# Eight-core hybrid decoder layer on Trainium2: three of the 24 weight-pair low parts are formed by GpSimd in place of VectorE

## The chip, the cores and the metric

The kernel runs on all eight cores of one Trainium2 chip. Each core has its own 512 tokens (four blocks of 128) and one block of 128 tokens ahead of them, and the cores don't exchange anything. The metric is the device time in microseconds of the slowest core, as the median of the runs. Engines are named as in the profile: PE is TensorE's matmul, PEld its weight load, DVE is VectorE, ACT is ScalarE, POOL is GpSimd and SP is SyncE.

## The reference

One layer, D = 1024, 4096 tokens in float32. `h = rms_norm(x) * pre_g` is projected by `w_in` to `u`, `v` (gelu), `z_a` (silu), `q`, `k`, `v` of attention and `z_b` (silu).

```
A:  vn = layer_norm(v);  mixed = tril(w_s) @ vn (per chunk of 128, 8 groups) + b_s
    y_a = u * mixed * silu(z_a)
B:  softmax over the last 128 keys with a relative bias and a sink, 8 heads, 2 kv heads
    y_b = attention * silu(z_b)
out = x + rms_norm(concat(y_a, y_b) @ w_out) * post_g
```

## The kernel before, in words

Each float32 matrix product is made of three products in fp32r: an operand is split into a high part (a copy to fp32r) and a low part (the operand less its high part), and PE multiplies high by high, high by low and low by high (`products`, L418). For the weights ACT makes the high part and DVE the low part.

The projections after q, k and v work through six weight groups of 1024 x 512: VA, U, ZB, ZA and the two halves of w_out. Each group comes in four pairs of contraction tiles into one of two slots of a ring. For each pair SP issues the load (`load_pair`, L268), ACT makes the high part (`split`, L657, recorded at L648) and counts `w_hi_set`, and DVE makes the low part (`split`, L922, recorded at L924, 128 x 1024 elements) and counts `w_lo_set`. PE waits for `w_lo_set` at every second tile of a group's first unit (L487); there are four units of 24 matmuls of 512 columns for each group.

The order of the work on every engine is written out by hand. PE runs the units one after another (`project`, L472), and puts the attention steps in between them at fixed tiles (L620 to L634): score(n) at tile 8 + 22n, turn_probs(n, 0) and (n, 1) at 14 and 17 tiles after it, attend(n) at 24 after it. score(n) for n over 0 waits for the maxima of the block before it, for `p_lo_set` of 2n (the low parts of the block before it, `probs_lo`, recorded at L1029) and for `q_stacked` (`stack_q_lo`, recorded at L976). turn_probs(n, half) waits for `probs_set` (`normalise`, recorded at L1021 to L1023).

The DVE list (L1143 to L1242) runs, around the change: stack_q_lo(1), probs_lo(0, 0), probs_lo(0, 1), split(U, 2), split(U, 3), stats_v(0), stats_v(1), soft_max(1), ...; then stack_q_lo(2), split(ZB, 0), split(ZB, 1), gain_v(0), gain_v(1), soft_max(2), leave_attention(1), split(ZB, 2), normalise(2, 0), normalise(2, 1), split(ZB, 3), probs_lo(2, 0), ...; then leave_mix(3), split(ZA, 2), split(ZA, 3), leave_zb(3). soft_max ends with three operations on rows of eight: L1013 (maximum), L1014 and L1016, which counts `max_set`; ACT's exponentials(n) wait for it.

The POOL list (L398 to L411) is step_values, mask_probs(0), split_ws, mask_probs(1), bias_v(0), bias_v(1), mask_probs(2), split_v(0), split_v(1), mask_probs(3), halve_gain, four gate_b and finish_piece. mask_probs (L346) is four affine selects of 128 x 512, whose results attend(n) needs. bias_v (L383) and split_v (L389) are two-input operations of 128 x 1024 in SBUF; bias_v(n) waits for gain_v(n) of DVE (L1066).

The ACT list puts split(U, 2), split(U, 3), stack_q_hi(1), probs_hi(0, 0) behind one another, and split(ZB, 3) between leave(U, 1) and leave(U, 2).

Of the kernel before, what the change touches and what calls it, by code (L numbers as in the profile page):

```python
# [23 lines left out]
PAIRS = 4  # L24


def build(nc, x_t, x_rows, halo_mask, pre_g, w_in, ln_g, ln_b, w_spatial, b_spatial, sinks, rel_bias, w_out,
# [21 lines left out]
    with ctx:  # L49
# [129 lines left out]
        def sem(name):  # L179
            return ctx.enter_context(nc.semaphore(name))  # L180
# [24 lines left out]
            "ln_set", "vn_scaled", "vn_set", "mixed", "mix_read"))  # L205
        y_turned, yt_hi_set, yt_lo_set, y_projected, y_squared, y_gained_set, out_set = (sem(s) for s in (
            "y_turned", "yt_hi_set", "yt_lo_set", "y_projected", "y_squared", "y_gained_set", "out_set"))
        o_lo_copied = sem("o_lo_copied")
        v_stepped, v_step_hi, v_step_lo = (sem(s) for s in ("v_stepped", "v_step_hi", "v_step_lo"))
        wq_first_set, wq_first_in = sem("wq_first_set"), sem("wq_first_in")  # L210
        part_sq_set, sum_sq_set, root_set, dve_steps = (sem(s) for s in ("part_sq_set", "sum_sq_set", "root_set", "dve_steps"))
# [18 lines left out]


        SPLITS = [(g, i) for g in range(6) for i in range(PAIRS)]

        def split_count(g, i):
            return SPLITS.index((g, i)) + 1
# [78 lines left out]
        def _(pool):  # L314
# [35 lines left out]
            def step_values():  # L350

                pool.wait_ge(kv_copied, SLOTS)
                pool.tensor_tensor(v_steps, kv_tok[:, 1:SLOTS, KVW:], kv_tok[:, 0:OWN, KVW:],
                                   ALU.subtract).then_inc(v_stepped, 1)
                pool.wait_ge(v_step_hi, 1)
                pool.tensor_tensor(v_step[:, :, :, 1, :], v_steps.rearrange("p s (g d) -> p s g d", g=G),
                                   v_step[:, :, :, 0, :].bitcast(F32), ALU.subtract).then_inc(v_step_lo, 1)
# [28 lines left out]
            def split_v(pair):  # L386
# [2 lines left out]
                pool.tensor_tensor(v_lo[:, two, :], v_act[:, two, :], v_hi[:, two, :].bitcast(F32),  # L389
                                   ALU.subtract).then_inc(v_lo_set, 1)  # L390

            def gate_b(n):
                pool.wait_ge(o_read, n + 1)
                pool.wait_ge(zb_set, 1)
                pool.tensor_tensor(yb_t[:, n, :, :], yb_t[:, n, :, :], zb_t[:, :, token_slice(n)],
                                   ALU.mult).then_inc(b_gated, 1)

            step_values()  # L398
            mask_probs(0)
            split_ws()  # L400
            mask_probs(1)
            bias_v(0)
            bias_v(1)
            mask_probs(2)
            split_v(0)
            split_v(1)
            mask_probs(3)
            halve_gain()
            for n in range(OWN):
                gate_b(n)  # L410
# [3 lines left out]
        def _(pe):  # L414
# [57 lines left out]
            def project(g, t, between):  # L472
                m = OWN * g + t
                target = proj_banks[m % 2]

                if m == 0:

                    pe.wait_ge(rows_set, 2)
                elif m == 1:
                    pe.wait_ge(q_copied, 1)  # L480
                elif (m - 2) // OWN == ZB:
                    pe.wait_ge(zb_scaled, (m - 2) % OWN + 1)
                else:
                    pe.wait_ge(proj_read, m - 1 if m - 2 < OWN * ZB else m - 1 - OWN)
                for j, k in enumerate(tiles_of(g)):
                    if t == 0 and j % 2 == 0:
                        pe.wait_ge(w_lo_set, split_count(g, j // 2))  # L487
                    if g == ZB:

                        last = products(target[:, :], lambda w: ring[:, slot_of(g), k, w, t * P:(t + 1) * P],  # L490
                                        lambda part: xt[:, part, k, P:TOKENS], j == 0, j == KT - 1)
                    else:
                        last = products(target[:, :], lambda part: xt[:, part, k, token_slice(t + 1)],
                                        lambda w: ring[:, slot_of(g), k, w, :], j == 0, j == KT - 1)
                    if t == OWN - 1:
                        if j % 2 == 1:
                            last.then_inc(w_used, 1)
                    elif j == KT - 1:
                        last.then_inc(projected, 1)
                    for step in between.get((m, j), ()):  # L500
                        step()
# [92 lines left out]
            def project_y(o, between):  # L594
                t, a, e = OUT_CHUNKS[o]
                g, start = WO + a // HALF, a % HALF
                if o >= 4:

                    pe.wait_ge(y_gained_set, o - 3)
                if a == 0:  # L600
                    pe.wait_ge(yt_lo_set, 2 * t + 2)
                for j, k in enumerate(tiles_of(g)):
                    if t == 0 and j % 2 == 0:
                        pe.wait_ge(w_lo_set, split_count(g, j // 2))
                    last = products(wide[:, o % 4, 0:e - a], lambda part: yt[:, t % 2, part, k, :],
                                    lambda w: ring[:, slot_of(g), k, w, start:start + e - a], j == 0, j == KT - 1)
                    for step in between.get((o, j), ()):
                        step()
                last.then_inc(y_projected, 1)
# [275 lines left out]
        def _(dve):  # L885
# [283 lines left out]
            probs_lo(0, 0)  # L1169
            probs_lo(0, 1)  # L1170
            split(U, 2)
            split(U, 3)
            stats_v(0)
            stats_v(1)
            soft_max(1)
# [15 lines left out]
            split(ZB, 2)  # L1191
            normalise(2, 0)
            normalise(2, 1)
            split(ZB, 3)
            probs_lo(2, 0)
            probs_lo(2, 1)
            stack_q_lo(3)
# [13 lines left out]
            leave_mix(2)  # L1211
            leave_mix(3)
            split(ZA, 2)
            split(ZA, 3)
            leave_zb(3)
            leave_attention(3)
            split(WO, 0)
# [66 lines left out]
```

## Time and profile before

| | us |
|---|---|
| median of 3 runs | 211.83 (211.72 to 212.05) |
| the profiled execution's own time | 213.33 |
| its span, slowest core (core 2) | 211.3 |
| spans of the eight cores | 207.5 to 211.3 |
| PE busy | 200.4 (95%) |
| DVE busy | 140.9 (67%) |
| ACT busy | 116.3 (55%) |
| POOL busy | 49.2 (23%) |

A timeline row gives the start from the beginning of the span, the duration, the engine, the line and the operation, and the names and shapes; where several like operations stand in one row the duration is that of all of them, and a bracket gives the idle time ahead of it and what ended it. Durations overlap by some hundredths of a microsecond from one instruction to the next, as an instruction starts before the one ahead of it has left the record.

### The profile page before, as it was taken

What the parts mean: (1) busy time and instruction counts of PE and PEld (TensorE: products, weight loads), DVE (VectorE), ACT (ScalarE), POOL (GpSimd) and SP (SyncE); (2) the same over time, 40 slices, a digit from 0 to 9 for tenths busy, and PEclk for the clock granted to TensorE, in tenths of its full rate; (3) what the DMA queues carried; (4) which work ended last, traced back from release to release, by engine and by line L of the source; (5) the groups of instructions that cost most, each with busy time, mean ns of one, the idle gap of its engine ahead of it and who ended that gap; (6) DMA issues with size and microseconds to landing.
All of it is one profiled execution on the core that took longest, in us unless ns stands there. A gap on an engine that the chain in (4) does not pass through costs nothing.

```text
span 211.3 us, 2721 instructions; the slowest of 8 cores (207.5 to 211.3 us)
## 1 busy us (share of the span) xinstructions
PE 200.4 (95%) x1006; PEld 168.1 (80%) x1006; DVE 140.9 (67%) x245; ACT 116.3 (55%) x216; POOL 49.2 (23%) x47
## 2 busy tenths in 40 slices
PE   8599998999999999999999999999999999999970
PEld 6388887888888888878888788888888888888870
DVE  2378436397699999899977986939653836261423
ACT  4075248667799929994994762676413761311120
POOL 1011001050420390065415802929000000000003
PEclk9979999999999999999999999999999999999996
DMA  6999999959300481000480203793028302323202
GB/s 113 256 285 303 287 328 319 319 167 295 139 0 3 110 238 48 0 3 0 118 252 31 99 2 79 156 232 134 0 51 249 97 3 99 99 99 102 99 0 99
DMA packets 12780, 28.07 MB, mean 133 GB/s; under 512 B 1424, under 2 KB 1872, under 8 KB 12768
## 3 DMA queue, kind: packets, MB, share of 16 engines
q1 hardware_dynamic: 11760, 25.27, 40.9%
q0 software_dynamic: 720, 2.17, 3.3%
q10 hardware_dynamic: 288, 0.46, 0.7%
q8 instruction: 8, 0.13, 0.3%
q14 instruction: 4, 0.03, 0.1%
HBM read 25.28 MB, written 2.62 MB: 132 GB/s over the span
## 4 chain that ended last, share of the span: by engine, by line
PE 81%; DMA 8%; SPq 6%; DVE 1%; issue 1%; POOL 1%; ACT 1%; POOLq 0%
PE proj_a L422 21%; PE wide L422 21%; PE proj_b L422 21%; DMA wq_raw<-in_w_in 8%; PE wide L525 4%; PE pv L563 3%; PE wide L461 3%; SPq L281 3%; SPq L282 2%; PE wide L416 2%; PE pv L464 2%; PE pv L422 1%; PE pv L416 1%; PE wide L464 1%; PE proj_a L461 1%
## 5 line engine op out<-in xcount | busy, mean ns | idle before, releaser
L422 PE MATMUL wide<-ring,yt 128*128 128x512 f32 (+1 forms) x216 | 44.6, 366 | 0.0
L422 PEld LDWEIGHTS wide<-ring,yt 128*128 128x128 f32 x216 | 37.3, 189 | 6.5
L422 PE MATMUL proj_b<-ring,xt 128*128 128x512 f32 x144 | 35.3, 393 | 0.0
L422 PE MATMUL proj_a<-ring,xt 128*128 128x512 f32 x144 | 35.2, 393 | 0.0
L924 DVE TENSOR_TENSOR ring<-ring_raw,ring 128x1024 fp32r<-128x1024 f32 x24 | 29.5, 1255 | 6.7 <-ACT ring L648 6.6
L422 PEld LDWEIGHTS proj_a<-ring,xt 128*128 128x128 f32 x144 | 26.5, 188 | 5.5 <-ACT v_act L696 0.2
L422 PEld LDWEIGHTS proj_b<-ring,xt 128*128 128x128 f32 x144 | 26.6, 188 | 5.3
L648 ACT ACTIVATE ring<-ring_raw 128x1024 fp32r<-128x1024 f32 x24 | 24.9, 1054 | 9.8 <-DMA ring_raw<-in_w_out 7.5
L346 POOL TENSOR_SCALAR_AFFINE_SELECT probs_t<-probs_t 128x512 fp32r<-128x512 f32 x16 | 14.7, 938 | 38.4 <-ACT probs_t L648 37.1
L461 PE MATMUL wide<-xt,wq 128*128 128x512 f32 x72 | 21.4, 403 | 2.3 <-DVE wq L910 2.3
L777 ACT ACTIVATE squares_out<-wide 128x512 f32<-128x512 f32 (+1 forms) x9 | 4.9, 548 | 27.4 <-PE wide L422 27.4
L461 PEld LDWEIGHTS wide<-xt,wq 128*128 128x128 f32 x72 | 14.1, 196 | 5.1 <-DVE wq L910 2.8
L464 PE MATMUL pv<-wq,xt 128*128 128x256 f32 x72 | 15.9, 289 | 0.0
L369 POOL TENSOR_SCALAR y_gained<-y_gained,small 128x256 f32<-128x256 f32 x1 | 1.4, 1382 | 59.2 <-DVE small L1133 59.2
L648 ACT ACTIVATE xt<-xt_raw,gain 128x640 fp32r<-128x640 f32 x8 | 6.7, 832 | 13.6 <-DMA xt_raw<-in_x_turned 13.5
L464 PE MATMUL wide<-wq,xt 128*128 128x256 f32 x48 | 13.7, 286 | 0.0
L1104 DVE TENSOR_TENSOR y_gained<-wide,post_gain 128x512 f32<-128x512 f32 (+1 forms) x9 | 5.6, 627 | 11.6 <-ACT squares_out L777 11.6
L464 PEld LDWEIGHTS pv<-wq,xt 128*128 128x128 f32 x72 | 12.4, 196 | 1.1
L422 PE MATMUL proj_a<-xt,ring 128*128 128x512 f32 x48 | 12.7, 396 | 0.0
L728 ACT ACTIVATE probs<-probs,row 128x128 f32<-128x128 f32 x32 | 12.4, 390 | 0.0
L422 PE MATMUL proj_b<-xt,ring 128*128 128x512 f32 x48 | 11.8, 394 | 0.0
L912 DVE SCALAR_TENSOR_TENSOR xt<-xt_raw,gain,xt 128x640 fp32r<-128x640 f32 x8 | 7.1, 884 | 5.2 <-ACT xt L648 5.1
(146 smaller groups left out, 323.8 us busy)
## 6 DMA issues: line engine op xcount, KB each, us to landing
ring_raw<-in_w_in SPq DMA_DIRECT2D x16, 512.0 KB, 7.9
ring_raw<-in_w_out SPq DMA_DIRECT2D x8, 512.0 KB, 5.8
xs<-in_x_rows SPq DMA_DIRECT2D x6, 512.0 KB, 6.7
wq_raw<-in_w_in SPq DMA_DIRECT2D x7, 384.0 KB, 10.2
xt_raw<-in_x_turned SPq DMA_DIRECT2D x7, 320.0 KB, 10.4
out<-xs SPq DMA_DIRECT2D x7, 256.0 KB, 2.0
zb_t<-in_x_rows SPq DMA_DIRECT2D x2, 512.0 KB, 19.4
u_act<-in_x_rows SPq DMA_DIRECT2D x1, 512.0 KB, 20.7
```

Source lines behind the costliest of these rows:

```text
L281: sp.dma_start(xt_raw[:, 1, k, :], x_tiles[k]).then_inc(xt_in[k], 16)
L346: pool.affine_select(out=probs_t[:, 1, part, heads, :], in_=probs_t[:, 0, part, heads, :].bitcast(F32), compare_op=ALU.is_ge, fill=0.0, ba ...
L416: return pe.transpose(target, source, ident[:, :])
L422: ins = pe.matmul(target, stationary(part), moving(w), start=(first and part == 0 and w == 0), stop=(last and part == 1))
L461: pe.matmul(q_banks[j], wq[:, wq_place(k), w, j * P:(j + 1) * P], xt[:, part, k, P:TOKENS], start=start, stop=stop)
L464: last = pe.matmul(kv_banks[slot], xt[:, part, k, token_slice(slot)], wq[:, wq_place(k), w, BW:QKV], start=start and slot < 3, stop=stop a ...
L525: last = pe.matmul(wide[:, h // 2, (h % 2) * 2 * P:(h % 2 + 1) * 2 * P], q_stack[:, h, :], moving, start=(part == 0), stop=(part == 1))
L563: last = pe.matmul(pv[0:(2 - part) * HD, g, :], values, probs_t[:, s, part, GH * g:GH * g + GH, :].rearrange("p h q -> p (h q)"), start=(j ...
L648: return act.activation(target, source, ACTF.Copy, scale=scale)
L728: last = act.activation(probs[:, h, :], probs[:, h, :], ACTF.Exp, bias=neg_max[:, h:h + 1], accum_out=row_sum[:, h:h + 1])
L912: dve.scalar_tensor_tensor(out=xt[:, 1, k, :], in0=xt_raw[:, 1, k, :], scalar=gain[:, k:k + 1], in1=xt[:, 0, k, :].bitcast(F32), op0=ALU.mult,
L924: dve.tensor_tensor(ring_part(ring, g, i, 1), ring_part(ring_raw, g, i, 1), ring_part(ring, g, i, 0).bitcast(F32), ALU.subtract).then_inc( ...
```

## The change

Three calls of `split` leave the DVE list: (U, 3), (ZB, 3) and (ZA, 3), the last pair of each of three groups. POOL gets a function `split` with the same subtraction, which waits for the same `w_hi_set` and counts a semaphore of its own, `w_lo_beside`. It is called between step_values and mask_probs(0), between mask_probs(1) and bias_v(0), and between mask_probs(3) and halve_gain. PE waits for `w_lo_beside` at these three pairs; the counts of `w_lo_set` are renumbered for the 21 that DVE keeps.

```diff
--- before.py
+++ after.py
@@ -205,7 +205,7 @@
             "ln_set", "vn_scaled", "vn_set", "mixed", "mix_read"))
         y_turned, yt_hi_set, yt_lo_set, y_projected, y_squared, y_gained_set, out_set = (sem(s) for s in (
             "y_turned", "yt_hi_set", "yt_lo_set", "y_projected", "y_squared", "y_gained_set", "out_set"))
-        o_lo_copied = sem("o_lo_copied")
+        o_lo_copied, w_lo_beside = sem("o_lo_copied"), sem("w_lo_beside")
         v_stepped, v_step_hi, v_step_lo = (sem(s) for s in ("v_stepped", "v_step_hi", "v_step_lo"))
         wq_first_set, wq_first_in = sem("wq_first_set"), sem("wq_first_in")
         part_sq_set, sum_sq_set, root_set, dve_steps = (sem(s) for s in ("part_sq_set", "sum_sq_set", "root_set", "dve_steps"))
@@ -230,6 +230,9 @@
 
 
         SPLITS = [(g, i) for g in range(6) for i in range(PAIRS)]
+
+        POOL_SPLITS = [(U, PAIRS - 1), (ZB, PAIRS - 1), (ZA, PAIRS - 1)]
+        DVE_SPLITS = [s for s in SPLITS if s not in POOL_SPLITS]
 
         def split_count(g, i):
             return SPLITS.index((g, i)) + 1
@@ -389,6 +392,11 @@
                 pool.tensor_tensor(v_lo[:, two, :], v_act[:, two, :], v_hi[:, two, :].bitcast(F32),
                                    ALU.subtract).then_inc(v_lo_set, 1)
 
+            def split(g, i):
+                pool.wait_ge(w_hi_set, split_count(g, i))
+                pool.tensor_tensor(ring_part(ring, g, i, 1), ring_part(ring_raw, g, i, 1),
+                                   ring_part(ring, g, i, 0).bitcast(F32), ALU.subtract).then_inc(w_lo_beside, 1)
+
             def gate_b(n):
                 pool.wait_ge(o_read, n + 1)
                 pool.wait_ge(zb_set, 1)
@@ -396,15 +404,18 @@
                                    ALU.mult).then_inc(b_gated, 1)
 
             step_values()
+            split(U, 3)
             mask_probs(0)
             split_ws()
             mask_probs(1)
+            split(ZB, 3)
             bias_v(0)
             bias_v(1)
             mask_probs(2)
             split_v(0)
             split_v(1)
             mask_probs(3)
+            split(ZA, 3)
             halve_gain()
             for n in range(OWN):
                 gate_b(n)
@@ -484,7 +495,10 @@
                     pe.wait_ge(proj_read, m - 1 if m - 2 < OWN * ZB else m - 1 - OWN)
                 for j, k in enumerate(tiles_of(g)):
                     if t == 0 and j % 2 == 0:
-                        pe.wait_ge(w_lo_set, split_count(g, j // 2))
+                        if (g, j // 2) in POOL_SPLITS:
+                            pe.wait_ge(w_lo_beside, POOL_SPLITS.index((g, j // 2)) + 1)
+                        else:
+                            pe.wait_ge(w_lo_set, DVE_SPLITS.index((g, j // 2)) + 1)
                     if g == ZB:
 
                         last = products(target[:, :], lambda w: ring[:, slot_of(g), k, w, t * P:(t + 1) * P],
@@ -601,7 +615,7 @@
                     pe.wait_ge(yt_lo_set, 2 * t + 2)
                 for j, k in enumerate(tiles_of(g)):
                     if t == 0 and j % 2 == 0:
-                        pe.wait_ge(w_lo_set, split_count(g, j // 2))
+                        pe.wait_ge(w_lo_set, DVE_SPLITS.index((g, j // 2)) + 1)
                     last = products(wide[:, o % 4, 0:e - a], lambda part: yt[:, t % 2, part, k, :],
                                     lambda w: ring[:, slot_of(g), k, w, start:start + e - a], j == 0, j == KT - 1)
                     for step in between.get((o, j), ()):
@@ -1169,7 +1183,6 @@
             probs_lo(0, 0)
             probs_lo(0, 1)
             split(U, 2)
-            split(U, 3)
             stats_v(0)
             stats_v(1)
             soft_max(1)
@@ -1191,7 +1204,6 @@
             split(ZB, 2)
             normalise(2, 0)
             normalise(2, 1)
-            split(ZB, 3)
             probs_lo(2, 0)
             probs_lo(2, 1)
             stack_q_lo(3)
@@ -1211,7 +1223,6 @@
             leave_mix(2)
             leave_mix(3)
             split(ZA, 2)
-            split(ZA, 3)
             leave_zb(3)
             leave_attention(3)
             split(WO, 0)
```

## Rows read from the trace of the kernel before

**Rows 1.** The page: the chain that ended last, shares of the span by engine

```profile
PE 81%; DMA 8%; SPq 6%; DVE 1%; issue 1%; POOL 1%; ACT 1%; POOLq 0%
```

**Rows 2.** The timeline of PE: start us, us, engine, line, op, names, shapes, count

```profile
70.00 3.67 PE L422 MATMUL proj_a<-ring,xt 128*128 128x512 f32 x15
73.51 2.08 PE L525 MATMUL wide<-k_stack,q_stack 128*128 128x256 f32 x16
...
76.82 0.62 PE L563 MATMUL pv<-probs_t,v_prev 128*128 128x512 f32 x2
...
89.68 3.68 PE L422 MATMUL proj_b<-ring,xt 128*128 128x512 f32 x15
93.59 2.15 PE L525 MATMUL wide<-k_stack,q_stack 128*128 128x256 f32 x16 [0.23 <-DVE q_stack L976]
...
104.91 2.21 PE L422 MATMUL proj_b<-xt,ring 128*128 128x512 f32 x9
106.96 0.60 PE L416 MATMUL wide<-ident,probs 128*128 128x128 f32 x4
...
138.63 4.24 PE L422 MATMUL proj_b<-ring,xt 128*128 128x512 f32 x18
```

**Rows 3.** The timeline of DVE: L1016 in the second and in the fourth softmax

```profile
81.40 0.17 DVE L1016 TENSOR_TENSOR row<-row,neg_sink 128x8 f32<-128x8 f32 x1
...
119.34 2.32 DVE L1016 TENSOR_TENSOR row<-row,neg_sink 128x8 f32<-128x8 f32 x1
```

**Rows 4.** The timeline of POOL: the two low parts of the values

```profile
116.88 4.76 POOL L389 TENSOR_TENSOR v_lo<-v_act,v_hi 128x1024 fp32r<-128x1024 f32 x2 [3.14 <-ACT v_hi L648]
```

**Rows 5.** The timeline of DVE: the second of the two splits from 73.23, by itself

```profile
74.42 1.65 DVE L924 TENSOR_TENSOR ring<-ring_raw,ring 128x1024 fp32r<-128x1024 f32 x1
```

**Rows 6.** The timeline of POOL: the last of the first four masks, by itself

```profile
74.95 1.62 POOL L346 TENSOR_SCALAR_AFFINE_SELECT probs_t<-probs_t 128x512 fp32r<-128x512 f32 x1
```

**Rows 7.** The timeline of ACT: the high parts of pairs 2 and 3 of U

```profile
67.99 2.00 ACT L648 ACTIVATE ring<-ring_raw 128x1024 fp32r<-128x1024 f32 x2
```

**Rows 8.** The timeline of DVE, ahead of the second score

```profile
70.61 1.39 DVE L976 TENSOR_TENSOR q_stack<-q_t,q_stack 64x512 fp32r<-64x512 f32 x2 [0.34 <-ACT q_stack L648]
72.03 1.29 DVE L1029 TENSOR_TENSOR probs_t<-wide,probs_t 128x512 fp32r<-128x512 f32 x2
73.23 2.84 DVE L924 TENSOR_TENSOR ring<-ring_raw,ring 128x1024 fp32r<-128x1024 f32 x2
```

**Rows 9.** The timeline of POOL: the first four masks

```profile
71.86 0.64 POOL L346 TENSOR_SCALAR_AFFINE_SELECT probs_t<-probs_t 128x512 fp32r<-128x512 f32 x1 [9.95 <-ACT probs_t L648]
72.79 3.78 POOL L346 TENSOR_SCALAR_AFFINE_SELECT probs_t<-probs_t 128x512 fp32r<-128x512 f32 x3 [0.29 <-DVE probs_t L1029]
```

**Rows 10.** The timeline of ACT: high part of the last ZB pair, start of exponentials(2)

```profile
95.75 1.05 ACT L648 ACTIVATE ring<-ring_raw 128x1024 fp32r<-128x1024 f32 x1
...
103.19 0.21 ACT L726 ACTIVATE row<-row 128x8 f32<-128x8 f32 x1 [0.47 <-DVE row L1016]
```

**Rows 11.** The timeline of DVE, from stack_q_lo(2) to normalise(2, 0)

```profile
91.61 1.73 DVE L976 TENSOR_TENSOR q_stack<-q_t,q_stack 64x512 fp32r<-64x512 f32 x2
...
102.25 0.70 DVE L1014 SCALAR_TENSOR_TENSOR row<-row,neg_sink 128x8 f32<-128x8 f32 x1
...
106.02 0.69 DVE L1023 TENSOR_TENSOR probs<-probs,row 128x512 f32<-128x512 f32 x1
```

**Rows 12.** The timeline of POOL: the two bias additions

```profile
97.26 5.67 POOL L383 TENSOR_TENSOR v_act<-v_act,ln_bias 128x1024 f32<-128x1024 f32 x2 [3.43 <-DVE v_act L1066]
```

**Rows 13.** The timeline of POOL: halve_gain and the four gate_b

```profile
134.39 2.78 POOL L362 TENSOR_SCALAR post_gain<-post_gain 128x1024 f32<-128x1024 f32 x1
141.08 6.48 POOL L395 TENSOR_TENSOR q_t<-q_t,zb_t 128x512 f32<-128x512 f32 x4 [3.92 <-ACT zb_t L701]
```

**Rows 14.** The timeline of DVE: pairs 2 and 3 of ZA

```profile
135.74 2.35 DVE L924 TENSOR_TENSOR ring<-ring_raw,ring 128x1024 fp32r<-128x1024 f32 x2
```

**Rows 15.** The windows: stretch, its us, PE, PEld, DVE, ACT, POOL busy, PEclk, DMA

```profile
8.00:14.00 6.00, 4.90 (x19) 4.07 (x20) 4.81 (x6) 2.85 (x4) 0.00 (x0) 0.72 0.94 275
```

## The prediction

> **What bounds the kernel now.** I read the page first. PE is busy for 200.4 of 211.3 us (the table above), and the chain that ended last is PE for 81% [rows 1]. The reader is to see that from about 35 us to 205 us nothing else stands in that chain: PE works through its list, and each wait of PE in there is time of the kernel. So work taken from DVE gives nothing by itself. It counts only where PE waits for DVE, and work given to POOL counts where it makes PE wait.
>
> The timeline of PE shows where that is, if one looks at starts and not at busy time. Nine matmuls of 512 columns ahead of turn_probs(2, 0) take 2.05 us from start to start (104.91 to 106.96), 0.228 each, so fifteen are 3.41. The fifteen ahead of score(1) take 3.51, and those ahead of score(2) 3.91 [rows 2]. So PE already waits 0.10 and 0.50 us there. And what turn_probs(2, 0) waits for ends at 106.02 + 0.69 = 106.71 [rows 11], 0.25 us before it, which is as close as score(2) follows its own releaser (93.34 to 93.59). Three places in the list thus have no slack worth the name, and DVE feeds all three.
>
> **What a POOL operation does to DVE.** At 119.34 DVE starts an operation on eight elements, which takes 0.17 us in another softmax; here it takes 2.32 and ends at 121.66 [rows 3]. POOL's second low part of the values, of the form that the change adds, ends at 121.64 [rows 4]. It works the other way too: the DVE split at 74.42 ends at 76.07, and the mask that started at 74.95 takes 1.62 instead of 0.64 and ends at 76.57, 0.50 after it [rows 5, 6, 9]. So an operation of DVE with two inputs in SBUF and one of POOL that reads SBUF exclude each other; the later one ends at the end of the first plus its own time less some 0.15 us, and a queue on both sides alternates. DVE operations with one input in PSUM don't take part: the two of probs_lo from 72.03 take 1.29, beside a mask [rows 8, 9].
>
> **The change, part by part.** It removes three DVE operations of about 1.2 us each (2.35 for two [rows 14]) and adds three on POOL of 2.4 each (4.76 for two [rows 4]). POOL has the time. The question is what those 2.4 us stand in front of. PE needs the three low parts late: the U pair six tiles into its unit, beyond attend(0) at 76.82 and five tiles of 0.68 us [rows 2], so after 80.2, and the others in the same place of their groups, so the new PE waits cost nothing. No DMA issue moves on POOL, and SP's loads wait for PE's counts and shift with it.
>
> First place, (U, 3). ACT has the high part at 67.99 + 2.00 = 69.99 [rows 7]. POOL, idle since its value steps, starts 0.1 later and holds SBUF from 70.09 to 72.50. stack_q_lo(1), two operations with both inputs in SBUF, is issued at 70.61, behind it [rows 8]. The first half ends at 72.50 + 0.69 - 0.15 = 73.04 instead of about 71.31. The first mask, which started at 71.86 [rows 9], is waiting by now and goes next, to 73.04 + 0.64 - 0.15 = 73.53. The second half ends at 73.53 + 0.54 = 74.07, where it ended at 72.00. probs_lo(0, 0) and (0, 1) follow with 1.32, to 75.39 in place of 73.32. score(1) waits for both and started 0.19 after their end [rows 2, 8], so PE is **2.07 us** later. The bounds: 1.6 if the mask doesn't go between the halves, 2.1 if it does; I take the latter, since the rows alternate. The masks themselves, now until 76.57 [rows 9], end at about 77.6, and attend(0) is then due at 78.9.
>
> Between the places. DVE has a split less, but it comes 2.07 late, so against PE it is ahead by only what lies beyond ACT's exponentials, about 0.4 us. The wait of 0.50 at score(2) hangs on turn_probs(1, 1) of PE, ACT's copy, probs_lo(1, 1) and stack_q_lo(2), with 1.73 us in contention with two masks [rows 11]. Its bounds are a gain of 0.50 (all of the wait) and a loss of 0.2 (the queue taken in the other order). I take 0, as the chain starts from PE itself and DVE's lead is used up at probs_lo(1, 1).
>
> Second place, (ZB, 3), in times of before. The high part is there at 95.75 + 1.05 = 96.80 [rows 10]. bias_v(0) started at 97.26, and now stands behind the split. POOL has three operations in a row, 3 x 2.4 us, with DVE's second gain_v between or ahead of them: they end at about 105.1 in place of 97.26 + 5.67 = 102.93 [rows 12]. In the third softmax L1014 was held by the last of them until 102.95 [rows 11]. Now L1014 and L1016 both fall under the additions, and L1016 ends at about 105.2 in either order of gain_v and split. Exponentials(2) start at 105.2 instead of 103.19 [rows 10]. DVE itself is as late: leave_attention(1), split(ZB, 2), then normalise(2, 0), whose product ended at 106.71 and now ends at 108.7. turn_probs(2, 0) follows by 0.25, at 108.95 instead of 106.96: **2.0 us**. Bounds: 1.5, if L1014 and L1016 both go ahead of the second addition's end by the queue's luck, and 2.2. What is late next, ACT's copies and score(3), is late by the same 2.0, and the split taken out after normalise(2, 1) only lengthens an idle gap.
>
> Third place, (ZA, 3). POOL runs it from 134.34 to 136.8, and halve_gain, at 134.39 before, follows; even behind DVE's split it ends by 140.5, and gate_b(0), next on POOL, started at 141.08, with its silu [rows 13]. DVE's split(ZA, 2), at 135.74 [rows 14], is held until 136.75 and ends at 137.8; PE needs it two tiles beyond 138.63 [rows 2], at 140.0, and the last zb step starts no later than before, since one split is gone. Cost 0; the cover is 2.2 us for PE and 0.6 for gate_b.
>
> The page "SBUF — State Buffer" of the Trainium skill (section "SBUF: two separate sides") states the exclusion for such pairs as a rule: the second to start waits for the whole of the first. One pair here doesn't follow it: halve_gain on POOL is recorded from 134.39 for 2.78 us, and two DVE splits inside it take 2.35, no more than two undisturbed ones [rows 13, 14]. By the rule the sum is the 4.1 below; by that pair, if the new split behaved likewise, it would be the no-lock rival below.
>
> **The sum** is 2.07 + 0 + 2.0 + 0 = 4.1 us on a span of 211.3, to 215.4; the execution's own 213.33 would be 217.4. The median of the runs shown is 1.5 below that execution; the same 4.1 goes on it: 211.83 + 4.1 = **215.9 us**. The eight cores show the same order at all three places, so the slowest one moves with the rest.
>
> **Rivals.** (a) Only the first delay is real, 2.1 us: 213.9. For it, the second hangs on a longer chain, and PE being late might give DVE slack; against it, that chain starts from ACT and PE steps that are as late. (b) The first is the one that vanishes, and the second stays: 213.8. That needs stack_q_lo(1) to be issued before POOL starts, 0.5 us earlier than it is; unlikely. (c) No lock for this operation, as halve_gain suggests: DVE is only relieved, stack_q_lo(2) is ready earlier and the 0.50 at score(2) goes, 211.3. It decides at score(1): if stack_q_lo(1) is held for less than 0.5 us in all, the gain outweighs it. Against it stands the row at 119.34, on the same form of operation. (d) The pauses of 2 us lower PE's clock. In the early stretch of 8 to 14 us, where PE had been waiting for weights, the granted clock was 0.72 instead of 1.00 [rows 15], 6 x 0.28 = 1.7 us lost; PE had also just started then. One such drop gives 217.6. That the change doesn't do what it says isn't open: counts and waits match.
>
> **How the numbers follow.** Both delays 0.68 (own range 214.6 to 216.6, from the bounds 1.6 + 1.5 - 0.5 and 2.1 + 2.2 + 0.2, the lowest corner left out); (a) 0.11; (b) 0.03; (c) 0.11; (d) 0.07. The range must leave out at most 0.2: from 213.6, which takes in (a) and (b), to 217.0, below most of (d). What this kernel's measurement can tell from no change is 0.2%, 0.42 us. In (c) I give 0.07 to faster and 0.04 to the same, with 0.02 more for a small net sum: faster 0.07, same 0.06, slower 0.87.
>
> **What would show it.** Right: in the timeline of DVE stack_q_lo(1) takes about 3.5 us instead of 1.39; PE has idle times of about 2 us ahead of score(1) and of turn_probs(2, 0), and none at the third place; exponentials(2) start late by 2 us against PE; DVE's busy time falls by less than 3.6, as waiting counts as busy. Wrong: L976 at 1.39 under a POOL split, or PE without idle time while the median moves.

## The result

The changed kernel takes 217.67 us (median of 4 runs, 216.38 to 217.90), beside 211.94 for the kernel before on the same chip (211.72 to 212.75). The ratio is 1.0238, with a 95% interval of 1.0202 to 1.0275: by it the change costs 5.0 us, 0.9 more than the 4.1 of the forecast (by the two medians 5.7). On the prediction's 211.83 the ratio gives 216.9 us, inside its range of 213.6 to 217.0; the median itself lies above that range. For e5b and e9 to e12 below no ratio is given, and of e9 to e11 only some cores are read, as in nearly all executions on their chips some or all cores ran at a lowered granted clock for most of the span. The profiled execution has a span of 216.0 us on its slowest core, core 6. From the page of the profile after, the busy time by engine and the chain that ended last:

```profile
PE 202.4 (94%) x1006; PEld 169.0 (78%) x1006; DVE 142.4 (66%) x242; ACT 116.1 (54%) x216; POOL 56.2 (26%) x50
...
PE 74%; DVE 12%; ACT 8%; DMA 3%; issue 1%; POOL 1%; POOLq 0%; SPq 0%; DVEq 0%; ACTq 0%
```

POOL has 7.0 us more (56.2 instead of 49.2). DVE has three operations fewer and yet 1.5 us more (142.4 instead of 140.9): time in which it is held counts as busy. The chain, beside [rows 1], shows where: PE has 74% of it instead of 81%, and DVE 12% and ACT 8% where each had 1%. The chain now leaves PE at the new waits and runs back through DVE's and ACT's steps.

The timeline of PE after (core 6), at the places of [rows 2]:

```profile
68.47 3.67 PE L433 MATMUL proj_a<-ring,xt 128*128 128x512 f32 x15
73.97 3.45 PE L539 MATMUL wide<-k_stack,q_stack 128*128 128x256 f32 x16 [1.83 <-DVE probs_t L1043]
77.22 1.11 PE L433 MATMUL proj_a<-ring,xt 128*128 128x512 f32 x3
...
91.75 3.68 PE L433 MATMUL proj_b<-ring,xt 128*128 128x512 f32 x15
95.73 2.14 PE L539 MATMUL wide<-k_stack,q_stack 128*128 128x256 f32 x16 [0.30 <-DVE q_stack L990]
...
107.05 2.20 PE L433 MATMUL proj_b<-xt,ring 128*128 128x512 f32 x9
110.76 0.66 PE L427 MATMUL wide<-ident,probs 128*128 128x128 f32 x4 [1.51 <-DVE probs L1037]
```

Compare starts. The fifteen matmuls ahead of score(1) take 5.50 us (3.51 before), those ahead of score(2) 3.98 (3.91), the nine ahead of turn_probs(2, 0) 3.71 (2.05). So there are two new pauses, of 1.99 and 1.66 us, and nearly nothing between them. A third figure had no such place in the sum: score(1) itself, from its start to the next matmul, takes 3.25 us on this core, and 1.92 before (1.98 or 1.99 on the six cores of the change whose clock stays full). The windows of core 6 after say why (the columns are those of [rows 15]; the granted clock is the third number from the right):

```profile
66.00:72.00 6.00, 6.00 (x30) 4.65 (x28) 5.60 (x5) 5.92 (x9) 3.44 (x2) 1.00 0.30 87
72.00:75.00 3.00, 1.17 (x7) 1.06 (x7) 2.97 (x5) 0.43 (x1) 1.67 (x3) 0.89 0.77 182
75.00:78.00 3.00, 3.00 (x15) 2.86 (x14) 2.38 (x5) 0.00 (x0) 3.00 (x3) 0.54 0.43 168
78.00:81.00 3.00, 3.00 (x15) 2.23 (x14) 2.90 (x5) 0.80 (x2) 0.48 (x1) 1.00 0.51 130
```

PE is idle through most of the stretch from 72 to 75 us, then the granted clock is 0.89 and 0.54 of full speed in two windows of 3 us: for part of that time PE runs at 1.2 in place of 2.4 GHz. The loss is 3 x 0.11 + 3 x 0.46 = 1.7 us at most.

The first place, in the timelines of DVE and then of POOL after, as [rows 8, 9]:

```profile
69.10 3.45 DVE L990 TENSOR_TENSOR q_stack<-q_t,q_stack 64x512 fp32r<-64x512 f32 x2 [0.35 <-ACT q_stack L662]
72.58 1.29 DVE L1043 TENSOR_TENSOR probs_t<-wide,probs_t 128x512 fp32r<-128x512 f32 x2
```

```profile
68.56 2.41 POOL L397 TENSOR_TENSOR ring<-ring_raw,ring 128x1024 fp32r<-128x1024 f32 x1 [8.16 <-ACT ring L662]
70.92 1.09 POOL L349 TENSOR_SCALAR_AFFINE_SELECT probs_t<-probs_t 128x512 fp32r<-128x512 f32 x1
```

POOL's split starts at 68.56 and ends at 70.97; stack_q_lo(1), issued at 69.10, takes 3.45 us in place of 1.39. The first mask is recorded from 70.92 for 1.09: it goes between the two halves. score(1) starts 0.10 after probs_lo's end at 73.87.

The second place, as [rows 10 to 12], in the timelines of POOL, DVE and ACT after:

```profile
98.95 3.44 POOL L397 TENSOR_TENSOR ring<-ring_raw,ring 128x1024 fp32r<-128x1024 f32 x1 [4.03 <-ACT ring L662]
102.36 4.76 POOL L386 TENSOR_TENSOR v_act<-v_act,ln_bias 128x1024 f32<-128x1024 f32 x2
```

```profile
104.07 0.71 DVE L1028 SCALAR_TENSOR_TENSOR row<-row,neg_sink 128x8 f32<-128x8 f32 x1
104.82 2.32 DVE L1030 TENSOR_TENSOR row<-row,neg_sink 128x8 f32<-128x8 f32 x1
...
110.01 0.69 DVE L1037 TENSOR_TENSOR probs<-probs,row 128x512 f32<-128x512 f32 x1
```

```profile
107.17 0.21 ACT L740 ACTIVATE row<-row 128x8 f32<-128x8 f32 x1 [2.32 <-DVE row L1030]
```

The split takes 3.44 because DVE's second gain_v goes first, the two additions run until 107.12, L1028 (L1014 before) is held for 0.71 and L1030 (L1016 before) for 2.32, and the exponentials start at 107.17. They started 9.60 us after score(2) in before and start 11.44 after it here.

The third place, as [rows 13, 14], POOL and then DVE:

```profile
138.35 2.40 POOL L397 TENSOR_TENSOR ring<-ring_raw,ring 128x1024 fp32r<-128x1024 f32 x1
140.73 3.74 POOL L365 TENSOR_SCALAR post_gain<-post_gain 128x1024 f32<-128x1024 f32 x1
144.82 6.48 POOL L403 TENSOR_TENSOR q_t<-q_t,zb_t 128x512 f32<-128x512 f32 x4 [0.34 <-ACT zb_t L715]
```

```profile
139.72 2.11 DVE L938 TENSOR_TENSOR ring<-ring_raw,ring 128x1024 fp32r<-128x1024 f32 x1
141.76 0.68 DVE L977 TENSOR_TENSOR zb_t<-proj_a,rstd_rows 128x512 f32<-128x512 f32 x1
```

POOL has 0.34 us to spare ahead of gate_b and DVE's split is held for 0.9. PE's matmuls follow each other there as before.

### The profile page after: what moved, and what is told of

It reads as the page before. It is cut to its first block, busy times and chain, and to the rows that moved or that the text cites. A ratio compares the mean times of both kernels' runs of the same rounds, so it can differ in the third digit from the quotient of the medians.

```text
span 216.0 us, 2721 instructions; the slowest of 8 cores (212.1 to 216.0 us)
## 1 busy us (share of the span) xinstructions
PE 202.4 (94%) x1006; PEld 169.0 (78%) x1006; DVE 142.4 (66%) x242; ACT 116.1 (54%) x216; POOL 56.2 (26%) x50
## 4 chain that ended last, share of the span: by engine, by line
PE 74%; DVE 12%; ACT 8%; DMA 3%; issue 1%; POOL 1%; POOLq 0%; SPq 0%; DVEq 0%; ACTq 0%
PE wide L433 20%; PE proj_b L433 14%; PE proj_a L433 13%; PE wide L472 8%; PE pv L475 4%; DMA wq_raw<-in_w_in 3%; PE proj_a L472 3%; PE wide L539 3%; PE wide L475 3%; PE pv L577 3%; DVE q_stack L990 2%; ACT ring L662 2%; DVE ring L938 2%; ACT probs L742 1%; PE wide L427 1%; PE pv L433 1%
## 5 line engine op out<-in xcount | busy, mean ns | idle before, releaser
L938 DVE TENSOR_TENSOR ring<-ring_raw,ring 128x1024 fp32r<-128x1024 f32 x21 | 26.1, 1268 | 7.3 <-ACT ring L662 7.1
L349 POOL TENSOR_SCALAR_AFFINE_SELECT probs_t<-probs_t 128x512 fp32r<-128x512 f32 x16 | 13.7, 871 | 31.4 <-ACT probs_t L662 29.1
L742 ACT ACTIVATE probs<-probs,row 128x128 f32<-128x128 f32 x32 | 12.4, 387 | 0.0
L539 PE MATMUL wide<-k_stack,q_stack 128*128 128x256 f32 x64 | 9.8, 314 | 2.2 <-DVE probs_t L1043 1.8
L539 PEld LDWEIGHTS wide<-k_stack,q_stack 128*128 128x128 f32 x64 | 9.2, 218 | 3.5 <-issue 3.4
```

The costliest lines, as they stand in the source:

```text
L349: pool.affine_select(out=probs_t[:, 1, part, heads, :], in_=probs_t[:, 0, part, heads, :].bitcast(F32), compare_op=ALU.is_ge, fill=0.0, ba ...
L539: last = pe.matmul(wide[:, h // 2, (h % 2) * 2 * P:(h % 2 + 1) * 2 * P], q_stack[:, h, :], moving, start=(part == 0), stop=(part == 1))
L742: last = act.activation(probs[:, h, :], probs[:, h, :], ACTF.Exp, bias=neg_max[:, h:h + 1], accum_out=row_sum[:, h:h + 1])
L938: dve.tensor_tensor(ring_part(ring, g, i, 1), ring_part(ring_raw, g, i, 1), ring_part(ring, g, i, 0).bitcast(F32), ALU.subtract).then_inc( ...
```

## The experiments

One number serves for all of them: the **list time**, from the start of score(0) to the end of PE's last matmul, worked out on each core from its timeline of PE. It leaves out the start, which varies with the loads. Before it is 149.7 to 149.9 us on all eight cores, whose clock is full all that way. One core each of e1, e2, e3 and e4 (cores 4, 6, 0 and 1), at full clock too, is 0.6 to 1.3 us above the value in the table: PE waits there for ACT or DVE some 13 us behind score(0), ahead of all the places of the change, and why these cores do isn't known. The same timelines give the pauses. In the table "late" is how much longer the step from the start of the matmuls ahead took than in before; a core with a fall is one on which some attention step or stretch behind a pause runs slow.

| kernel | median | ratio (95%) | late at score(1), score(2), turn_probs(2, 0), score(3) | list time without a fall | cores with a fall |
|---|---|---|---|---|---|
| before | 211.4 to 211.9 | 1 | 0, 0, 0, 0 | 149.8 | none of 8 |
| the change | 217.67 | 1.0238 | 1.97, 0.08, 1.66, 0.12 | 153.8 | 6 and 7: 155.7, 155.6 |
| e1, U alone | 214.85 | 1.0169 (1.012 to 1.0218) | 1.97, 0.10, 0, 0.20 | 152.2 | 0: 153.7 |
| e2, ZB alone | 214.55 | 1.0151 (1.0105 to 1.0196) | 0, 0, 2.02, 0.11 | 152.0 | 0 and 2: 153.4, 153.9 |
| e3, ZA alone | 211.63 | 1.002 (0.9995 to 1.0044) | 0, 0, 0, 0 | 149.8 | none behind the change |
| e4, U in four pieces | 212.21 | 1.0036 (1.0006 to 1.0065) | 0.40, 0.10, 0, 0.20 | 150.6 | none at these places |
| e6, DVE late | 213.22 | 1.0089 (1.0054 to 1.0124) | 1.77, 0, 0, 0 | 151.7 | none of 8 |
| e7, U behind the masks | 212.06 | 1.0034 (1.0009 to 1.006) | 0, 0.10, 0, 0.20 | 150.2 | none of 8 |
| e8, queries first | 211.46 | 1.0002 (0.9969 to 1.0036) | 0, -0.33, +0.44, -0.14 | 149.8 | none of 8 |

**Each pair alone (e1, e2, e3).** The short edit, for e1; e2 and e3 keep one of the other two calls:

```diff
-        POOL_SPLITS = [(U, PAIRS - 1), (ZB, PAIRS - 1), (ZA, PAIRS - 1)]
+        POOL_SPLITS = [(U, PAIRS - 1)]
# POOL's list keeps split(U, 3); split(ZB, 3) and split(ZA, 3) are back in their places on DVE
```

> Only the U pair goes to POOL, ZB and ZA stay on DVE. Theory (POOL's 2.4 us and DVE's operations with two SBUF inputs exclude each other, at two separate places): stack_q_lo(1) takes 3.45 us instead of 1.39, score(1) starts 1.97 us later, turn_probs(2, 0) has no pause. From the start of score(0) to PE's last matmul 149.8 + 2.0 = 151.8 us on cores at full clock; the median is 2.0 above before, up to 3.8 where the clock of the slowest core falls after the pause. Rival 1 (the second pause only follows from DVE having been made late by the first): both pauses are there, 153.8 and 4 to 5.8 us. Rival 2 (no exclusion): at or below before.

> Only the ZB pair goes to POOL. Theory: score(1) as in before (3.51 us from the start of the fifteen matmuls ahead of it), L1016's row in the third softmax takes 2.3 us, turn_probs(2, 0) starts 1.7 us late, score(0) to the last matmul 149.8 + 1.7 to 1.9 = 151.5 to 151.7 us, median 1.7 to 2.0 above before. Rival 1 (the second pause follows from the first): no pause at turn_probs(2, 0), median within 0.4 of before.

> Only the ZA pair goes to POOL. Theory: the cover holds, DVE's split(ZA, 2) is held by about 1 us and nobody waits; no new pause of PE, 149.8 us from score(0) to the last matmul, median within 0.4 us of before. Rival (gate_b or leave_zb comes late): a pause of PE ahead of the first y turn or the output projection, 0.5 us or more above before.

The two pauses are independent: each is there without the other, so the rival that the second follows from the first is out, and with it the idea that one place could catch up the time of the other. ZA costs nothing that can be told, as its cover said. e1 and e2 together give 3.2%, more than the 2.4% of both: the second pause is shorter in the change (1.66, not 2.02), and the falls of the clock don't add, as only the slowest core counts; the intervals overlap, so this difference isn't shown by the times alone. In e2 POOL's split begins ahead of the second gain_v, the other way round than in the change (POOL, DVE and then PE, core 0):

```profile
94.41 2.56 POOL L397 TENSOR_TENSOR ring<-ring_raw,ring 128x1024 fp32r<-128x1024 f32 x1 [3.06 <-ACT ring L660]
96.93 5.74 POOL L386 TENSOR_TENSOR v_act<-v_act,ln_bias 128x1024 f32<-128x1024 f32 x2
```

```profile
93.49 4.56 DVE L1078 TENSOR_TENSOR v_act<-v_act,ln_gain 128x1024 f32<-128x1024 f32 x2
...
102.72 0.17 DVE L1028 TENSOR_TENSOR row<-row,neg_sink 128x8 f32<-128x8 f32 x1
```

```profile
106.50 0.66 PE L425 MATMUL wide<-ident,probs 128*128 128x128 f32 x4 [1.86 <-DVE probs L1035]
106.91 3.89 PE L431 MATMUL proj_b<-xt,ring 128*128 128x512 f32 x9
```

Here DVE's gain_v is held by the split itself (4.56 us for two in place of 2.35) and all that follows on DVE is late. L1028 (L1016 before) takes its 0.17: the 2.3 expected for it missed. The pause of PE is 2.02 all the same; the nine matmuls behind turn_probs(2, 0) then take 3.89 in place of 2.32 on this core, which is again a slow clock behind a pause.

**Cut in pieces (e4, e10).**

```diff
-                pool.tensor_tensor(ring_part(ring, g, i, 1), ring_part(ring_raw, g, i, 1),
-                                   ring_part(ring, g, i, 0).bitcast(F32), ALU.subtract).then_inc(w_lo_beside, 1)
+                for half in range(2):
+                    for quarter in range(2):
+                        cols = slice(quarter * 256, quarter * 256 + 256)
+                        last = pool.tensor_tensor(... [:, half, cols] of the same three ..., ALU.subtract)
+                last.then_inc(w_lo_beside, 1)
```

> The U pair alone goes to POOL, as four operations of 256 elements a partition in place of one of 1024. Theory (each side waits only for the operation that the other has running): DVE's stack_q_lo halves are each held by at most one piece of about 0.7 us, so stack_q_lo(1) takes 2.0 to 2.8 instead of 3.45 and score(1) starts 0.6 to 1.4 us late; the median is 0.6 to 1.4 above before, less than for the undivided one. Rival (POOL's total time counts, however it is cut, as the mask behind it is what DVE or PE waits for): the same 2 us or more as undivided.

> The change as it is, with each POOL split in four operations of 256 elements. Theory (two different mechanisms: at the first place DVE is held by the split itself, at the second by the two bias additions, which the split has pushed later as a whole): score(1) only 0.40 us late, turn_probs(2, 0) late by 1.6 to 2.2 as with the undivided split; median 2.2 to 3.5 above before. Rival (both places are a direct hold by the split): both shrink, median less than 1.2 above before.

In e4, in the timelines of DVE and POOL (core 4), POOL is busy for 3.73 us in place of 2.41 and yet DVE's two operations take 1.89 and not 3.45:

```profile
69.27 1.89 DVE L992 TENSOR_TENSOR q_stack<-q_t,q_stack 64x512 fp32r<-64x512 f32 x2 [0.34 <-ACT q_stack L664]
```

```profile
68.73 3.73 POOL L400 TENSOR_TENSOR ring<-ring_raw,ring 128x256 fp32r<-128x256 f32 x4 [8.16 <-ACT ring L664]
```

The pause falls from 1.97 to 0.40, below the 0.6 to 1.4 expected (and the 1.89 below 2.0 to 2.8). So what DVE loses at the first place follows the length of the POOL operations that its own meet, not POOL's time in all. e10 has the pieces at all three places. Read from its cores 0 and 1, score(1) is 0.40 late, but turn_probs(2, 0) 2.08, more than the 1.66 with the undivided splits. In the timelines of PE, POOL and DVE of core 1:

```profile
70.01 2.14 PE L543 MATMUL wide<-k_stack,q_stack 128*128 128x256 f32 x16 [0.25 <-issue]
...
105.69 0.66 PE L431 MATMUL wide<-ident,probs 128*128 128x128 f32 x4 [1.92 <-DVE probs L1041]
```

```profile
93.45 3.88 POOL L400 TENSOR_TENSOR ring<-ring_raw,ring 128x256 fp32r<-128x256 f32 x4 [4.01 <-ACT ring L666]
97.29 4.76 POOL L386 TENSOR_TENSOR v_act<-v_act,ln_bias 128x1024 f32<-128x1024 f32 x2
```

```profile
99.76 2.32 DVE L1034 TENSOR_TENSOR row<-row,neg_sink 128x8 f32<-128x8 f32 x1
```

The bias additions are pushed behind all four pieces and end at 102.05, and L1034 (L1016 before) is held under the second (2.32 us, as in the change). Small pieces cure the direct hold and not the queue behind it: in the change the two places are two mechanisms. With the order of e2 the second is a direct hold too, of gain_v, at the same price; that order in pieces wasn't tried.

**POOL work that reads nothing (e5b).** Left out are the low parts of the two pairs, which are zero:

```diff
+                pool.memset(ring_part(ring, g, i, 1).bitcast(F32), 0.0).then_inc(w_lo_first, 1)
+                pool.wait_ge(w_lo_first, POOL_SPLITS.index((g, i)) + 1)
+                pool.memset(ring_part(ring, g, i, 1).bitcast(F32), 0.0).then_inc(w_lo_beside, 1)
# in place of the subtraction, for U and ZB; ZA on DVE
```

> U and ZB go to POOL at the places of the change, but in place of the subtraction POOL writes zeros twice, one after the other, into the low part: it waits for the same count and takes a place in the same order, yet reads nothing. Left out: the low parts of these two pairs are zero. Theory (what costs at score(1) is the shared read of SBUF): stack_q_lo(1) takes 1.4 to 2.0 us in place of 3.45 and score(1) is at most 0.4 us late; at the second place the additions still come behind the memsets, so L1016 may be held there and turn_probs(2, 0) up to 1.7 late. Rival (the order on POOL alone costs, the masks being late): score(1) 1 us or more late with stack_q_lo(1) undisturbed.

Of it only DVE's and POOL's times are used. DVE and then POOL, core 5:

```profile
71.78 1.39 DVE L990 TENSOR_TENSOR q_stack<-q_t,q_stack 64x512 fp32r<-64x512 f32 x2
```

```profile
71.22 0.95 POOL L397 MEMSET ring<- 128x1024 f32 x1 [8.15 <-ACT ring L662]
72.23 0.95 POOL L399 MEMSET ring<- 128x1024 f32 x1
```

POOL writes 128 x 1024 elements twice around DVE's two operations, and they take 1.39, as in before. The wait for `w_hi_set`, the place in the order and 1.9 us of POOL's time are there; the reads are gone (and with them each operation is shorter, 0.95 for 2.41), and so is the hold. At the second place the additions come behind the memsets, up to 109.89, and L1028 (L1014 before) takes 1.90 us in place of 0.70: there the place in POOL's order is enough to hold DVE. What PE loses by it isn't read from this run.

**The pause without POOL (e6, e11).** POOL as in before; DVE is late at the same place by its own work.

```diff
             copy_rstd()
+            copy_rstd()
+            copy_rstd()
+            copy_rstd()
             stack_q_lo(1)
# e11: one more
```

> POOL as before; DVE makes copy_rstd four times in place of once ahead of stack_q_lo(1), 3 x 0.7 us of plain DVE time at the same place and no contention. Theory (PE has no slack at score(1), so any lateness of DVE is a pause, whatever its cause; and a pause of 2 us is enough for the clock to fall on some cores): score(1) 1.7 to 2.0 us late on all cores, one or two of the eight cores show a slower score(1) with a lower granted clock behind it, median 2 to 4 above before. Rival (slack elsewhere catches the time up; the clock fell for another reason that goes with POOL's work): median less than 1 above before, or the pause without any fall of the clock behind it.

> As e6 with copy_rstd five times in place of four: PE's pause ahead of score(1) 2.5 us in place of 1.8, POOL as before. Theory (a pause somewhat longer than e6's makes the clock fall on some cores, whatever made the pause): at least one of the eight cores shows a granted clock below 1 behind score(1) and a score step of over 2.1 us, and the median is more than 2.5 us, the pause, above before. Rival (the fall goes with POOL's work or with chance at start): full clock behind score(1) on all cores, median 2.3 to 2.7 above before.

In e6 score(1) is 1.77 late on every core, the list time is 151.7, and the time 1.0089 of before, about the pause. But no core's clock falls: that half of the expectation missed. PE and the windows, core 4:

```profile
74.16 2.15 PE L525 MATMUL wide<-k_stack,q_stack 128*128 128x256 f32 x16 [1.60 <-DVE probs_t L1029]
```

```profile
75.00:78.00 3.00, 3.00 (x20) 2.55 (x20) 3.00 (x5) 0.69 (x1) 3.00 (x3) 1.00 0.42 161
78.00:81.00 3.00, 3.00 (x15) 2.38 (x14) 2.93 (x6) 1.42 (x2) 1.68 (x1) 1.00 0.61 175
```

In e11, read from cores 0, 1, 6 and 7, the pause is 2.5 us. The one execution that can be compared took 216.17 us, where three of e9 on the same chip took 210.34 to 211.31: at least 4.9 us for that pause, the way that was expected, by a single figure. Two of the four run at full clock behind it (list time 152.4), two don't (154.8 and 154.3). Core 0, PE and the windows:

```profile
66.89 3.69 PE L422 MATMUL proj_a<-ring,xt 128*128 128x512 f32 x15
72.91 3.62 PE L525 MATMUL wide<-k_stack,q_stack 128*128 128x256 f32 x16 [2.31 <-DVE probs_t L1029]
```

```profile
72.00:75.00 3.00, 2.10 (x10) 2.12 (x11) 3.00 (x4) 0.00 (x0) 2.73 (x3) 0.64 0.85 270
75.00:78.00 3.00, 3.00 (x16) 2.65 (x16) 2.96 (x6) 0.69 (x1) 3.00 (x2) 0.80 0.02 7
78.00:81.00 3.00, 3.00 (x15) 2.31 (x14) 2.90 (x6) 1.20 (x2) 0.43 (x1) 1.00 0.65 175
```

score(1) takes 3.45 us from its start to the next matmul (3.25 on core 6 of the change), with POOL doing nothing new. So the fall goes with the pause and needs none of POOL's new work. How often it comes: none of 8 cores behind the 1.66 us of the change's second place and none of 8 behind 1.77 in e6, 3 of 16 behind 1.97 at score(1) (the change and e1), 2 of 8 behind 2.02 in e2, 1 of 2 behind 2.08 in e10, 2 of 4 behind 2.5, and none of the 40 cores of before, e3, e4, e7 and e8, where no step is over 0.5 us late. These are too few to say that 1.77 us is safe, and what decides on a given core wasn't found.

**Placing U where nothing is held (e7).**

```diff
-            split(U, 3)
             mask_probs(0)
+            split(U, 3)
             split_ws()
# ZB's pair back on DVE
```

> U's pair on POOL behind mask_probs(0) in place of ahead of it, ZA's as in the change, ZB's on DVE. Theory: stack_q_lo(1) is free of POOL, score(1) as before (3.51), PE needs the pair only some 9 us later; DVE has 1.2 us less. No new pause; the median within 0.4 us of before, either way. Rival (split_ws, now later on POOL, holds L1014 and L1016 of the second softmax, as the additions did in the third): the exponentials start later and score(2) with them, 0.5 us or more above before.

stack_q_lo(1) takes 1.39 and score(1) is on time, as expected. The relief of DVE brings no gain, though, but 0.10 and 0.20 us more at score(2) and score(3). The rival's place is not it, as L1027 there takes 0.7 us only. The two stack_q_lo are (DVE, core 6):

```profile
89.98 2.09 DVE L989 TENSOR_TENSOR q_stack<-q_t,q_stack 64x512 fp32r<-64x512 f32 x2
...
110.21 1.97 DVE L989 TENSOR_TENSOR q_stack<-q_t,q_stack 64x512 fp32r<-64x512 f32 x2
```

They take 2.1 and 2.0 in place of 1.73: DVE reaches them a little earlier and meets the masks of POOL in the other order, so that both halves are held. That both are dearer is in the rows; that the order is the whole cause is my reading.

**Using the waits of before (e8, e9, e12).**

```diff
             normalise(1, 1)
+            stack_q_lo(2)
             stats_v(3)
...
             probs_lo(1, 1)
-            stack_q_lo(2)
...
+            stack_q_lo(3)
             probs_lo(2, 0)
             probs_lo(2, 1)
-            stack_q_lo(3)
# e9 and e12 also: normalise(2, 0), then split(ZB, 2), then normalise(2, 1)
```

> Splits as in before; stack_q_lo(2) moves ahead of stats_v(3), and stack_q_lo(3) ahead of probs_lo(2, 0). Theory (PE waits 0.50 and 0.15 us at score(2) and score(3) because the query parts come last on DVE, though their inputs are there early): the fifteen matmuls ahead of score(2) take 3.5 to 3.7 us in place of 3.91, the nine ahead of score(3) 2.05 in place of 2.20; 149.8 becomes 149.2 to 149.5 and the median 0.3 to 0.6 lower, at the limit of what can be told. Rival (the layer norm is delayed and something behind it waits in turn): no gain, or a new wait of PE elsewhere.

> The query parts first as in e8, and split(ZB, 2) between normalise(2, 0) and normalise(2, 1) in place of ahead of both; splits all on DVE. Theory (in e8 the 0.49 us gained at score(2) and score(3) came back as a wait of 0.44 at turn_probs(2, 0), because DVE is behind there): turn_probs(2, 0) has no wait, score(0) to the last matmul 149.3 to 149.4 us in place of 149.8, median 0.3 to 0.5 us lower than before. Rival (it comes back once more, at turn_probs(2, 1) or at the tile that needs the ZB pair 2): 149.8 again.

> The kernel of e9 once more, as its comparison had too few undisturbed runs of before beside it. Theory: its trace showed 149.5 to 149.6 us from score(0) to the last matmul where before has 149.8, so 0.2 to 0.3 us less, with shorter pauses that leave the clock alone; median 0.2 to 0.6 us under before, and the interval may well hold 1. Rival: nothing that can be told, or slower.

e8 gains 0.33 and 0.14 us at the two scores and gives 0.44 back as a new wait at turn_probs(2, 0) (PE, core 5):

```profile
105.33 0.66 PE L416 MATMUL wide<-ident,probs 128*128 128x128 f32 x4 [0.29 <-DVE probs L1023]
```

With split(ZB, 2) moved that wait is gone, but the list time is 149.5 to 149.6 in place of 149.8 on nine of the twelve cores read, and 149.8 to 150.9 on the other three, where 149.3 to 149.4 was expected; where the last 0.2 us went stays open. e9 and e12 are the same edit, run twice, and neither has a usable time of before beside it. No version here is shown to beat the kernel before.

## Why the prediction was right, and where it wasn't

*The bound.* Right: with PE's list continuous, every pause went through to the end. On the cores without a fall the list time grew by 4.0 us, and 1.97 + 0.08 + 1.66 + 0.12 make 3.8 of it; 0.07 more is score(1) itself (1.99 for 1.92), and the last 0.1 isn't placed. On three cores something else is added: the first 54 matmuls of the output projection took 12.4 to 12.6 us in before and take 13.2 on core 4, 13.1 on core 2 and 12.8 on core 6, all at full clock. That is why cores 2 and 4 have a list time of 154.5 and not 153.8. On core 4 the loads of w_out came late to ACT, which makes their high parts (timeline of ACT after, core 4):

```profile
161.80 1.06 ACT L662 ACTIVATE ring<-ring_raw 128x1024 fp32r<-128x1024 f32 x1 [4.99 <-DMA ring_raw<-in_w_out]
...
166.53 1.06 ACT L662 ACTIVATE ring<-ring_raw 128x1024 fp32r<-128x1024 f32 x1 [3.18 <-DMA ring_raw<-in_w_out]
```

The numbers in brackets are ACT's idle time, ended by the DMA of w_out. That these waits are what PE loses there is my reading; why the loads land later on these cores wasn't tried.

*First place.* Forecast 2.07 with the mask between the halves; measured 1.97 on every core, stack_q_lo(1) 3.45 (forecast about 3.5), by e5b from POOL's reads. The score followed its releaser by 0.10 and not 0.19, which is the 0.1 us of difference.

*Between the places.* Forecast 0 (bounds -0.50 and +0.2); measured +0.08.

*Second place.* Forecast 2.0, measured 1.66. Exponentials(2) are 1.84 us late against score(2), as the sum had it within 0.2. The term mis-sized is the lag: the prediction took the 0.25 us between normalise(2, 0) and turn_probs(2, 0) for no slack at all, while the matmul now starts 0.06 after it, so 0.19 of it was slack. e2 bears it out: its exponentials(2) are 2.21 us late against score(2) and its pause is 2.02, again 0.19 less. The prediction had L1016 end under the additions in either order of gain_v and split; in e2's order it doesn't, and the delay comes from gain_v.

*Third place.* Right, by e3 and by the rows. The cover for gate_b was 0.34 and not 0.6. halve_gain, held by DVE for 1.0 us, ends at 144.47, 1.86 behind the start of PE's eighteen matmuls, where the sum had 140.5 - 138.63 = 1.87. It is gate_b that was due sooner: DVE, a split lighter, reached the last zb step (L977, L963 before) 0.85 us ahead of those matmuls in place of 0.62. The timeline of PE after (core 6), then that of DVE before (core 2):

```profile
142.61 4.24 PE L433 MATMUL proj_b<-ring,xt 128*128 128x512 f32 x18
```

```profile
138.01 0.68 DVE L963 TENSOR_TENSOR zb_t<-proj_a,rstd_rows 128x512 f32<-128x512 f32 x1
```

*The clock.* This is the step that failed. I had it as rival (d) with 0.07, at 1.7 us, and left it out of the likeliest case. Its size was near: at either place a core whose clock fell comes out 1.4 to 1.6 us behind a core of the same run whose clock didn't, where 1.7 was the most that it could be. Its chance wasn't. The time is that of the slowest of eight cores, and each of the three profiled executions with a pause of 2 us (the change, e1, e2) has at least one core that fell. The timed runs point the same way: by its ratio e1 costs 0.0169 x 211.4 = 3.6 us where its list time without a fall grew by 2.4, and e2 3.2 where it grew by 2.2, but e6, where no core fell, 1.9 for 1.9. That is argued and not shown: the intervals (2.5 to 4.6, 2.2 to 4.1 and 1.1 to 2.6 us) reach down to about the growth alone, and in the profiled execution of e1 the slowest core (core 1) isn't the one that fell (core 0). With the term the sum of the likeliest case is 215.9 + 1.7 = 217.6. Its closeness to the median of 217.67 is in part luck: by the ratio, 216.9, the slowest core pays 0.9 us beyond the forecast and not 1.7, and the output projection adds 0.7 on cores that didn't fall. "The eight cores show the same order at all three places, so the slowest one moves with the rest" is true of the order and not of the clock.

*The range.* The upper corner of the prediction's own range is 211.83 + 2.1 + 2.2 + 0.2 = 216.3 us and not 216.6; nothing else rests on it.

*Rivals.* (a) and (b) are out by e1 and e2, (c) by e5b: the hold is there with the subtraction and gone with work that reads nothing.

On the rule of the page "SBUF — State Buffer" of the Trainium skill (section "SBUF: two separate sides"), that a GpSimd operation that reads SBUF and a VectorE operation with two SBUF inputs exclude each other for the whole instruction: the 3.45 us of stack_q_lo(1) under the split agree with it. The memsets of e5b, which read nothing and beside which DVE took its 1.39, lie outside what it forbids. halve_gain in before [rows 13, 14] stays the one pair that it doesn't fit. The prediction put both DVE splits inside it; only the first is (135.74 to 136.95, undisturbed, within 134.39 to 137.17), and the second runs past its end. One is enough against the rule, if POOL's recorded span of halve_gain can be trusted.

## What to carry to other kernels

In this kernel, work moved from VectorE to GpSimd is priced by the longest GpSimd operation, one that reads SBUF, that a VectorE operation with two SBUF inputs can meet, and by what stands behind it in GpSimd's order, not by idle shares. Look for the places where TensorE starts a step within 0.2 us of its releaser, by comparing the starts of like stretches: there every lateness is paid, less those 0.2 us at most. A pause of 2 us can cost a core some 1.5 us more in TensorE's clock, and the slowest of eight cores is what is timed: in each of the three profiled executions with such a pause one or two of the eight were hit.

## What the runs showed of the hardware that I had not expected

- PE's granted clock fell behind pauses of 1.97 us and more on some cores (8 of 30) and behind 1.77 us on none of eight. Behind 2.5 us it fell on two of four.
- halve_gain, POOL's scalar multiply of 128 x 1024, let a DVE split run inside it undisturbed in before [rows 13, 14], but was itself held in the change (3.74 in place of 2.78 us) behind a DVE split. An exclusion of whole operations doesn't explain the first.
- Four pieces of 256 elements take POOL 3.73 us where one of 1024 takes 2.41, and cost DVE less: 0.50 us in place of 2.06.
